# A hybrid attention and state-space encoder layer: recurrence scalings shared between ScalarE and VectorE, fixed-table stores behind the bias load, gate copies ahead of weight casts, residual stores held back

**Profile.** How to read it: one execution, slowest core, us unless ns; L and a number is a source line. 1 busy time by engine, 2 the same in 40 slices (tenths; PEclk the granted TensorE clock), 3 DMA queues, 4 the chain that set the end, 5 groups by cost and what they waited for, 6 DMA issues and landing times.

```text
span 2867.0 us, 36494 instructions
## 1 busy us (share of the span) xinstructions
PE 2781.1 (97%) x12752; PEld 2209.2 (77%) x12752; DVE 2007.4 (70%) x3128; ACT 1285.8 (45%) x2561; POOL 595.6 (21%) x845
## 2 busy tenths in 40 slices
PE   7999999999999999999999999999999999999997
PEld 5778777668787778888878787876677788888886
DVE  3657754884789987775747577458767777778656
ACT  4324555355643323344543255553666433333444
POOL 3723222560014430000100322227400000000001
PEclk9999999999999999999999999999999999999999
DMA  7452232314545541253532412332345222114334
GB/s 226 114 167 65 60 113 85 120 52 160 183 144 181 183 150 55 65 177 118 197 109 70 134 61 68 115 93 95 115 128 191 70 89 81 59 59 151 103 122 143
DMA packets 151253, 334.83 MB, mean 117 GB/s; under 512 B 22353, under 2 KB 25073, under 8 KB 151072
## 3 DMA queue, kind: packets, MB, share of 16 engines
q1 hardware_dynamic: 114864, 206.73, 22.6%
q0 software_dynamic: 36208, 125.77, 13.4%
HBM read 264.51 MB, written 69.90 MB: 117 GB/s over the span
## 4 chain that ended last, share of the span: by engine, by line
PE 78%; DVE 12%; issue 4%; ACT 4%; DMA 1%; POOL 1%; DVEq 0%; SPq 0%; ACTq 0%; POOLq 0%
PE A L1124 4%; PE A L1125 4%; PE A L1126 4%; PE G L1124 4%; PE A L1178 4%; PE A L1176 4%; PE A L1177 4%; PE G L1125 4%; PE G L1126 4%; PE G L671 4%; PE G L672 4%; PE G L673 4%; PE G L701 3%; PE G L702 3%; PE G L703 3%
## 5 line engine op out<-in xcount | busy, mean ns | idle before, releaser
L1772 DVE TENSOR_TENSOR wlo<-raw,whi 128x512 fp32r<-128x512 f32 x626 | 439.5, 708 | 466.6 <-ACT whi L1250 458.0
L1250 ACT CAST whi<-raw 128x512 fp32r<-128x512 f32 x630 | 383.4, 620 | 435.9 <-PE A L1178 151.6
L671 PE MATMUL G<-arena_rounded,whi 128*128 128x512 f32 x768 | 318.9, 415 | 10.8 <-DVE wlo L1772 8.0
L673 PE MATMUL G<-arena_rounded,wlo 128*128 128x512 f32 x768 | 304.3, 396 | 0.0
L672 PE MATMUL G<-arena_rounded,whi 128*128 128x512 f32 x768 | 304.2, 396 | 0.0
L1124 PE MATMUL G<-arena_rounded,whi 128*128 128x512 f32 x560 | 222.0, 396 | 0.6 <-DVE wlo L1772 0.4
L1124 PE MATMUL A<-arena_rounded,whi 128*128 128x512 f32 x560 | 221.8, 396 | 0.5 <-DVE wlo L1772 0.4
L1126 PE MATMUL A<-arena_rounded,wlo 128*128 128x512 f32 x560 | 221.5, 396 | 0.0
L1126 PE MATMUL G<-arena_rounded,wlo 128*128 128x512 f32 x560 | 221.5, 396 | 0.0
L1125 PE MATMUL G<-arena_rounded,whi 128*128 128x512 f32 x560 | 221.5, 395 | 0.0
L1125 PE MATMUL A<-arena_rounded,whi 128*128 128x512 f32 x560 | 221.4, 395 | 0.0
(11 more groups left out here) (361 smaller groups left out, 6161.8 us busy)
## 6 DMA issues: line engine op xcount, KB each, us to landing
raw<-w_gu_tiles SPq DMA_DIRECT2D x184, 256.0 KB, 3.3
raw<-w_out_rows SPq DMA_DIRECT2D x144, 256.0 KB, 2.8
raw<-w_tok_tiles SPq DMA_DIRECT2D x96, 256.0 KB, 2.7
raw<-w_in_tiles SPq DMA_DIRECT2D x92, 256.0 KB, 2.8
raw<-sums_of_down SPq DMA_DIRECT2D x88, 256.0 KB, 2.6
raw<-w_down_rows SPq DMA_DIRECT2D x66, 256.0 KB, 2.8
f_by_chunk<-small POOLq DMA_DIRECT2D x24, 512.0 KB, 4.5
arena<-w_down_rows POOLq DMA_DIRECT2D x22, 512.0 KB, 6.6
```

The lines of the kernel that those rows point to most:

```text
L671: nc.tensor.matmul(out, whi[:, u % SPLIT_SLOTS, w], hi, start=first, stop=False)
L673: return nc.tensor.matmul(out, wlo[:, u % SPLIT_SLOTS, w], hi, start=False, stop=last)
L1250: nc.scalar.copy(whi[:, u % SPLIT_SLOTS, w], weights_of(u)).then_inc(S["hi_split"], 1)
L1772: tt(wlo[:, u % SPLIT_SLOTS, w], weights_of(u), whi[:, u % SPLIT_SLOTS, w].bitcast(F), ALU.subtract).then_inc(S["lo_split"], 1)
```

**Old kernel.**

| what | us |
|---|---|
| median of three executions | 2870.53 |
| lowest, highest | 2870.37, 2874.61 |
| the profiled execution | 2868.67 |
| span of its trace | 2867.0 |
| TensorE busy | 2781.1 (97%) |
| VectorE busy | 2007.4 (70%) |
| ScalarE busy | 1285.8 (45%) |
| GpSimd busy | 595.6 (21%) |

**Reference program.**

```python
def encoder_layer(x, ...):
    h = rms_norm(x, norm_mix_pre)
    proj = h @ w_in                        # q, k, v (512 each), z (1024), xbc (1536), dt (32)
    attn = rms_norm(neighbourhood_attention(q, k, v, attn_rpb), attn_out_norm)
    xbc = silu(depthwise_conv(xbc)); dt = softplus(dt + dt_bias)
    y = ssd_scan(x, dt, ...) + flip(ssd_scan(flip(x), ...)) + x * d_skip
    ssd = rms_norm_by_group(y * silu(z))
    x = x + rms_norm(concat([attn, ssd]) @ w_out, norm_mix_post)
    h = rms_norm(x, norm_ffn_pre)
    f = (gelu(depthwise_conv(h @ w_gate)) * (h @ w_up)) @ w_down
    return x + rms_norm(f, norm_ffn_post)

def ssd_scan(x, dt, a, bmat, cmat):        # 8 chunks of 128 tokens, 16 heads of 64, state 128
    y_diag = (C_t . B_s) * exp(a_cs[t] - a_cs[s]) * xdt[s]      # within a chunk, s <= t
    states = decayed sums of B * xdt over the chunks before
    y_off  = (C_t . states) * exp(a_cs[t])                      # from the chunks before
    return y_diag + y_off
```

**Modification.** It has four parts. In the recurrence, each of VectorE's two scalings covers heads 8 to 15 only; heads 0 to 7 are scaled by ScalarE with eight instructions of 128x64 each, with the head's factor taken from a column of `scal`. `yib_out` and `yif_out` then count to 14, and everyone who waits for a scaling waits for both halves. ScalarE's order per chunk becomes: inner copy, first exponential, squares of the chunk before, second exponential, half of the scaling from behind, half of that from ahead; roots and scalings of finished chunks come one chunk later, between the exponentials. The copy of the first state goes from VectorE to ScalarE.

At the start GpSimd waits for the first weight unit instead of the second, and the eight bias DMAs, the wait for them and the load into the arena stand ahead of the fourteen fixed stores. In attention, `copy_z` stands ahead of the cast of its step. At the end of the out-projection, GpSimd waits until all but two units of that projection are used before it stores the first tile of x.

```diff
--- recurrence, who waits (TensorE and GpSimd alike)
-                                pe.wait_ge(S["yib_out"], nth("yib_out", c))
+                                pe.wait_ge(S["yib_out"], nth("yib_out", 2 * c))
-                            pe.wait_ge(S["yif_out"], nth("yif_out", c))
+                            pe.wait_ge(S["yif_out"], nth("yif_out", 2 * c))
--- attention, ScalarE
                 for st in range(UNITS + 1):
-                    split_to(min(ahead(st), UNITS_TO[J_OUT]))
                     if st >= 40 and st % 8 == 0 and st < UNITS:
                         copy_z((st - 40) // 8)
+                    split_to(min(ahead(st), UNITS_TO[J_OUT]))
--- recurrence, ScalarE
+                def first_heads(to, src, scales, c):
+                    for h in range(GH):
+                        m = nc.scalar.mul(to[:, h * SP_:(h + 1) * SP_], spans(src)[:, h * SP_:(h + 1) * SP_], scal[:, c, scales + h:scales + h + 1])
+                    return m
+                def half_behind(c):
+                    act.wait_ge(S["yib_done"], nth("yib_done", c + 1))
+                    first_heads(arena[:, SB + c, :], p0 if c else p2, ECS[1], c).then_inc(S["yib_out"], 1)
+                def half_ahead(c):
+                    act.wait_ge(S["yb_ready"], nth("yb_ready", c))
+                    act.wait_ge(S["yif_done"], nth("yif_done", c))
+                    first_heads(arena[:, SB + c - 1, :], p3, ECS[0], c).then_inc(S["yif_out"], 1)
                 att_root()
                 copy_cb(0)
                 decays(0, 0)
+                half_behind(0)
                 decays(0, 1)
                 for c in range(TT):
                     if c < TT - 1:
                         copy_cb(c + 1)
                         decays(c + 1, 0)
+                        if c:
+                            y_squares(c - 1)
+                        else:
+                            act.wait_ge(S["f_done"], nth("f_done", 1))
+                            nc.scalar.copy(arena[:, SF, :], spans(p3)).then_inc(S["f_read"], 1)
+                        if c == 4:
+                            y_roots(0)
+                        if c == 5:
+                            normed(0)
+                            normed(1)
+                        if c == 6:
+                            normed(2)
+                            att_first(0, (0, 1))
                         decays(c + 1, 1)
+                        if c + 1 < TT - 1:
+                            half_behind(c + 1)
+                        half_ahead(c + 1)
+                        if c == 6:
+                            att_first(0, (2, 3))
+                            y_squares(6)
+                            normed(3)
                     else:
                         y_hi(0)
-                    y_squares(c)
-                    if c == 3:
-                        y_roots(0)
-                    if c == 4:
-                        normed(0)
-                        normed(1)
-                    if c in (5, 6):
-                        normed(c - 3)
-                    if c == 6:
-                        att_first(0)
+                        y_squares(7)
--- recurrence, VectorE
+                def last_heads(ap):
+                    return heads(ap)[:, GH:SH, :]
-                    tt(heads(at), heads(spans(p0 if c else p2)), per_head(ECS[1], c), ALU.mult).then_inc(S["yib_out"], 1)
+                    tt(last_heads(at), last_heads(spans(p0 if c else p2)), last_scales(ECS[1], c), ALU.mult).then_inc(S["yib_out"], 1)
-                    tt(heads(arena[:, SB + c - 1, :]), heads(spans(p3)), per_head(ECS[0], c), ALU.mult).then_inc(S["yif_out"], 1)
+                    tt(last_heads(arena[:, SB + c - 1, :]), last_heads(spans(p3)), last_scales(ECS[0], c), ALU.mult).then_inc(S["yif_out"], 1)
-                    if c == 4:
+                    if c == 5:
                         roots(0)
-                        next_state(c)
+                        if c:
+                            next_state(c)
--- start, GpSimd (the eight bias DMAs, their wait and the arena load move up)
-            pool.wait_ge(S["weights_used"], 2)
+            pool.wait_ge(S["weights_used"], 1)
--- end of the out-projection, GpSimd
                 for i in range(4, TT):
                     load_residual(i)
+                pool.wait_ge(S["weights_used"], nth("weights_used", UNITS_TO[J_AHEAD] - 2))
                 for n, i in enumerate((4, 5, 6, 7, 0, 1, 2, 3)):
```

More of the change, by code:

```diff
@@ L951, in within @@
                         else:
-                            pe.wait_ge(S["yib_out"], nth("yib_out", 1))
+                            pe.wait_ge(S["yib_out"], nth("yib_out", 2))
                     for hd in range(GH):
@@ L963, in turn_y @@
                         if c == 0:
-                            pe.wait_ge(S["yif_out"], nth("yif_out", 7))
+                            pe.wait_ge(S["yif_out"], nth("yif_out", 14))
                         elif c == 1:
@@ L2046, in masses, with last_scales @@
                        cb(c, g).unsqueeze(1).broadcast_to([P, GH, P]), ALU.mult).then_inc(S["m_ready"], 1)
+                def last_heads(ap):
+                    return heads(ap)[:, GH:SH, :]
+                def last_scales(at, c):
+                    return scal[:, c, at + GH:at + SH].unsqueeze(2).broadcast_to([P, GH, SP_])
                 def from_behind(c):
@@ L2074, in next_state @@
                     dve.wait_ge(S["f_done"], nth("f_done", c + 1))
-                    if c:
-                        dve.wait_ge(S["sf_scaled"], nth("sf_scaled", c))
-                        m = tt(arena[:, SF, :], spans(p3), arena[:, SF, :], ALU.add)
-                    else:
-                        m = nc.vector.tensor_copy(arena[:, SF, :], spans(p3))
-                    m.then_inc(S["f_read"], 1)
+                    dve.wait_ge(S["sf_scaled"], nth("sf_scaled", c))
+                    tt(arena[:, SF, :], spans(p3), arena[:, SF, :], ALU.add).then_inc(S["f_read"], 1)
                 def roots(half):
@@ L2476, in _ @@
             pool.wait_ge(S["table_read"], 48)
-            pool.wait_ge(S["weights_used"], 2)
+            pool.wait_ge(S["weights_used"], 1)
+            for h in range(HEADS):
+                pool.dma_start(bass.AP(bias_dram.tensor, h * 64 * 960, [[64, 15], [960, 64], [1, 64]]),
+                               bass.AP(pad_dram.tensor, h * 15 * 127 + 63, [[127, 15], [-1, 64], [1, 64]])).then_inc(S["table_read"], 16)
+            pool.wait_ge(S["table_read"], 48 + 16 * HEADS)
+            pool.dma_start(arena[:, K:K + PAIRS, 0:960], bias_dram.rearrange("a p n -> p a n")).then_inc(S["table_read"], 16)
             for c in range(TT):
@@ L2484, in _ @@
             pool.dma_start(fixed_dram[:, T:T + HALF], t(2, HALF)[0:64]).then_inc(S["fixed_saved"], 16)
-            for h in range(HEADS):
-                pool.dma_start(bass.AP(bias_dram.tensor, h * 64 * 960, [[64, 15], [960, 64], [1, 64]]),
-                               bass.AP(pad_dram.tensor, h * 15 * 127 + 63, [[127, 15], [-1, 64], [1, 64]])).then_inc(S["table_read"], 16)
-            pool.wait_ge(S["table_read"], 48 + 16 * HEADS)
-            pool.dma_start(arena[:, K:K + PAIRS, 0:960], bias_dram.rearrange("a p n -> p a n")).then_inc(S["table_read"], 16)
             pool.wait_ge(S["table_read"], 48 + 16 * HEADS + 16)
@@ L2677, in _ @@
                 with_skip(0)
-                pool.wait_ge(S["yib_out"], nth("yib_out", 1))
+                pool.wait_ge(S["yib_out"], nth("yib_out", 2))
                 add(0, 0, "yb_ready")
@@ L2686, in _ @@
                         by_head(arena[:, XW, :], arena[:, XTOK + c, :], WST[0], c, "xw_ready")
-                        pool.wait_ge(S["yib_out"], nth("yib_out", c + 1))
+                        pool.wait_ge(S["yib_out"], nth("yib_out", 2 * c + 2))
                         add(c, c, "pool_step")
@@ L2690, in _ @@
                     if c:
-                        pool.wait_ge(S["yif_out"], nth("yif_out", c))
+                        pool.wait_ge(S["yif_out"], nth("yif_out", 2 * c))
                         add(c, c - 1, "yb_ready")
```

2 lines of the change are left out of this document (1 added, 1 removed).

**After the run.** Change in run time: +0.42%.

| | before | changed |
|---|---|---|
| median of the executions, us | 2870.74 | 2884.42 |
| lowest, highest, us | 2870.37, 2874.61 | 2882.56, 2888.28 |
| ratio, 95% interval | | 1.0042, 1.0031 to 1.0054 |
| the profiled execution, us | 2868.67 | 2888.28 |

A forecast was written before the change was run, and what follows sets the result against it. TensorE, busy 2781.1 of 2867.0 us, was taken to bound the kernel; 2868.67 + 12.0 - 3.9 - 1.7 + 1.1 = 2876.2, with 1.86 for the median 2878.0 us, range 2868 to 2887.

The forecast's parts named there:

- slower was given 0.55: Whole kernel: chance that the change is slower, above 2876.3 us; same had 0.37 and faster 0.08.
- The fixed tables, +12.0: Start: fixed stores behind the bias load release VectorE later and lengthen TensorE's stall at 49.20, +12.0 us once.
- The rival at +4: Start: fixed data run at the load's rate, so the stall grows by 4 us, not 12; 2870.0 us, chance 0.12.
- TensorE has no wait for it to give back.: Start: the table chain ends some 20 us earlier, but no wait of TensorE gains from it.
- The gate copies, -3.9: Second half of attention: the first copy starts 0.65 us earlier at each of TensorE's six waits, -3.9 us.
- the x stores, -1.7: End of output projection: held-back first two stores miss the last weight loads, 2.2 us gained less 0.5 lost: -1.7 us.
- my loss of 0.5 us to the gate weights: After the output projection: the delayed x stores take 0.5 us from the gate weights' loads.
- The recurrence, +1.1: Recurrence: ScalarE's scalings add 4.0 us per sequence, edges give most back; +0.55 per sequence, +1.1 us in two.
- the wait of the last eight: Recurrence period: the next inner product waits for ScalarE's sixteen scalings, starting 1.0 us late; +0.7 us in a period.
- the first chunk's wait: Recurrence, first chunk: half a scaling leaves the chain to the 2.06 us wait; with the first state's copy moved, -0.95 us.
- the roots: Recurrence: the square roots' two table loads now lie between the exponentials, -1.0 us per sequence.
- the two waits after the last chunk: Recurrence, end: attention casts done earlier, so waits of 0.71 and 0.95 us mostly go, -1.5 us per sequence.

The follow-up runs named there:

- the third order at the start: Kernel before with GpSimd's start reordered: first weight unit, eight bias transfers, fourteen fixed stores, then the wait for the bias and the load; 1.0011, +3 us.
- the second trace of the changed kernel: The whole changed kernel run again on another chip, against the kernel before: ratio 1.0038, +10.9 us.

**Why the prediction came out as it did.**

The sign and the range held: 2884.4 in 2868 to 2887, slower where slower was given 0.55. The likeliest value, 2878.0, was 6 us too low; the parts measured alone account for 1.3 of them (+8.8 against my +7.5).

- **The fixed tables, +12.0.** Right in mechanism and nearly in size: +13.2 us alone, VectorE released at 61.57 where 60.5 was said (60.17 in the run of the start alone). The bias landed at 37.65 instead of 34, 3.65 us late: I gave the last of it some 3 us behind its issue, from no row, and it took 6.0. The steps behind it were 2.6 us quicker than I put them: from the landing to the release I had 34 to 60.5, 26.5 us, and it took 23.9. The load is cheaper than I had it: for its data I let the stores stand back from 35 to 41.5, and it costs them 2 us. (16.0 us from 41.5 is 57.5, and not the 58.5 that I wrote; the 60.5 does not hang on it.) That the two errors nearly cancel is luck. The rival at +4 is out.
- **"TensorE has no wait for it to give back."** True, but only because the stall stood in front: without the stall the bias tables are the next wait. The term was right and its reason went one step too short.
- **The gate copies, -3.9, and the x stores, -1.7.** Together -5.5 us against -5.6. The copies' 4.7 us of waits went; the waits of line 1042 fell by 1.1 us, not 2.2, the wait of 1.85 us is still 0.96 where I had none over 0.6, and my loss of 0.5 us to the gate weights has no row.
- **The recurrence, +1.1.** Measured +1.1 (-1.4 to +3.4). The mechanism held as far as it went: sixteen scalings took 582.81 - 579.43 = 3.4 us, by 3.52 forecast, the inner product starts 5.46 us after the incoming product, by 5.54, and it waits for ScalarE while the incoming product no longer waits. That the period grew by 0.49 and not by 0.7 is a matter of size: on TensorE's side I added up the durations of products, 1.89 us for the last of them, and from its start to the next it is 589.61 - 587.84 = 1.77. What the prediction missed is a second wait: it let the exponents start on time. By its own numbers the first eight end at 564.6 + 1.76 = 566.4 and the exponents started at 566.13; I sized the wait of the last eight and passed over that of the first. That one makes 0.38 in the period when it stands alone; beside the longer one it hides. At the edges, the first chunk's wait fell from 2.06 to 1.52 us, but the one behind it rose from 0.68 (1.16 in the second sequence) to 1.65 (both in the run of the recurrence alone), the roots gave back 1.0 us as forecast (matmul against matmul in that run), and one of the two waits after the last chunk stayed (0.95), where I had most of both gone. So the loss in the periods and the gains at the edges both came smaller than I had them, and that their sum fits is in part luck.
- **The sum.** The parts alone give +8.8 against my +7.5. The whole gave +12 and +11, and the gap between parts and whole is inside the intervals: it stays open, but for the one long period that both traces of the whole show (1 to 1.6 us).
- **The price of a scaling.** The Trainium skill, page "ScalarE: Activation LUTs", section *What ACT_TABLE_LOAD costs*, makes it an estimated 0.24 us; here sixteen took 3.4, 0.21 each, nearer to the row of the 64x64 copies that the sum went by. That page's rule, in *Rules for kernel authors*, that a multiplication belongs on VectorE agrees with the trace in the price: eight heads take VectorE 0.68 us and ScalarE 1.75 us. The run without most of ScalarE's share shows that here nothing was to be won in the period by moving them.

**What to carry to other kernels.**

Look for the wait that stands in front of work that does not need it: one line put seven weight units later turned a loss of 12 us into a gain of 10. When work moves to an idle engine, price each consumer of its first half as well as of its last, and first ask whether the engine that sheds it was waiting at all; here it was, for 0.23 and 1.07 us, and the shed work only lengthened those waits. A wait for one transfer's landing costs that landing, 6.0 us here, to everything issued behind it; data that were merely ahead in the queue cost nothing to see for the eight bias transfers (21.0 us against 21.1) and 2 us for the load.

**What the hardware showed that was not expected.**

The granted clock fell to its lower level (0.5 of full speed, 1.2 GHz) for some microseconds not only at the start, in the recurrences' first chunks and at the end, as before, but at places that differ from run to run. Stretches of three traces (length, busy us and count by engine, granted clock, share of DMA, GB/s): the changed kernel; the kernel with the third order at the start, whose recurrence is that of before; and the recurrence's change alone.

```profile
520.00:527.00 7.00, 6.35 (x47) 5.39 (x47) 5.51 (x5) 3.19 (x6) 5.44 (x3) 1.00 0.78 229
527.00:534.00 7.00, 7.00 (x24) 4.93 (x24) 1.88 (x3) 4.24 (x7) 0.09 (x1) 0.51 0.62 163
...
643.00:650.00 7.00, 7.00 (x32) 6.61 (x31) 6.97 (x7) 5.67 (x17) 2.67 (x1) 0.52 0.00 0
```

```profile
628.00:635.00 7.00, 7.00 (x35) 7.00 (x35) 5.88 (x7) 4.73 (x12) 2.36 (x1) 0.51 0.00 0
```

```profile
622.00:664.00 42.00, 39.63 (x208) 31.95 (x206) 28.71 (x61) 31.65 (x85) 9.85 (x13) 1.00 0.52 186
```

In each stretch at 0.51 or 0.52 TensorE is busy throughout, so by an estimate each costs about half of its length, some 3.4 us. The two behind the recurrence (643 and 628 us) are of kernels with the new and with the old recurrence, and the kernel with the new recurrence alone has none there, nor has the second trace of the changed kernel; so the change is neither needed for them nor enough. Ahead of the one at 527 us TensorE had been busy for 6.35 of 7 us; the trace of the kernel before has none at that place, nor at three later ones (643, 1463 and 2060 us) where this execution has one. It lies 4 us above the median of its kernel; which of these stretches the other executions had, no trace tells. On one chip 21 executions of the kernel before went from 2868.09 to 2877.37 us. A stretch more or less is several microseconds in a single trace, and a difference of that size is to be read from waits and from many executions, not from one span.
